# Gated stage of a two-layer encoder trunk: the mixing product regrouped, its banks reassigned, and four additions moved ahead

### What is the reference?

```python
def gmlp_mixer(h, w_in, v_gain, w_s, b_s, w_out):
    uv = jax.nn.gelu(h @ w_in)
    u, v = jnp.split(uv, 2, axis=-1)
    v = rms_norm(v, v_gain)
    v = v.reshape(bsz, nb, SGU_BLOCK, SGU_GROUPS, SGU_GROUP_DIM)
    w = w_s * mask.astype(w_s.dtype)[None]
    v = jnp.einsum('gpq,bnqgc->bnpgc', w, v) + b_s.T[None, None, :, :, None]
    y = u * v.reshape(bsz, seq, GMLP_HIDDEN)
    return y @ w_out

def reference(...):
    for i in range(DEPTH):                 # DEPTH = 2
        hn = rms_norm(x, norm_mix_g[i])
        if i % N_MIXERS == 0:
            x = x + gmlp_mixer(hn, ...)
        else:
            x = x + chunk_attention(hn, ...)
        hn = rms_norm(x, norm_ffn_g[i])
        x = x + swiglu(hn, ...)
    return rms_norm(x, final_g)
```

### What does the change do?

The mixing product now takes the high and the low part of the weights w_s side by side as one operand of 256 columns: one matmul of v's high part with both, and one of v's low part with the high part alone, added to the first 128 columns. The results lie in the four PSUM banks 4 to 7, two for each of the two channel tiles, and VectorE takes them up in two passes, the second in place. u is always made in bank 1 (in the first group's start also in bank 3), GELU waits for u alone and not for the mixing, and the next u waits for GELU. The down part rotates over banks 0, 2 and 3. VectorE makes the group's first two additions ahead of the last event's multiplication, and two more between it and the low part. In the last group the spread of the norm comes behind two of the down part's first shares.

```diff
--- before.py
+++ after.py
@@ -204,8 +204,22 @@
         y_lo = sb("y_lo", d_at + 8 * KB, [P, 2, SEQ], F32R)
         mixed = sb("mixed", ring_at, [P, HALF])
         ws_raw = sb("ws_raw", ring_at + 2 * KB, [P, P])
-        ws_hi = sb("ws_hi", ring_at + 2 * KB + 512, [P, P], F32R)
-        ws_lo = sb("ws_lo", ring_at + 3 * KB, [P, P], F32R)
+        ws_parts = sb("ws_parts", ring_at + 2 * KB + 512, [P, 2 * P], F32R)
+        ws_hi, ws_lo = ws_parts[:, 0:P], ws_parts[:, P:2 * P]
+        mix = [t[:, :].rearrange("p (t n) -> p t n", t=4) for t in (scores, probs_t)]
+
+
+
+        def u_bank(start, f):
+            return bank[3] if start and f == 1 else bank[1]
+
+        def g_free(last, d):
+
+            used = [e for e in range(d) if g_at(last, e) == g_at(last, d)]
+            return used[-1] + 1 if used else 0
+
+        def g_at(last, d):
+            return 4 + (d - KT) % 3 if last and d >= KT else (0, 2, 3)[d % 3]
         bs = sb("bs", ring_at + 3 * KB + 512, [P, P])
         v_raw = [sb(f"v_raw{i}", ring_at + 4 * KB + 4 * KB * i, [P, 4, GDIM]) for i in range(NH2)]
         v_hi = [sb(f"v_hi{i}", ring_at + 12 * KB + 4 * KB * i, [P, 4, GDIM], F32R) for i in range(NH2)]
@@ -246,6 +260,7 @@
         ws_in, ws_masked, ws_hi_done, ws_lo_done = sem("ws_in"), sem("ws_masked"), sem("ws_hi_done"), sem("ws_lo_done")
         vs_hi, vs_lo = sem("vs_hi"), sem("vs_lo")
         mix_done = sem("mix_done")
+        u_done = sem("u_done")
 
         class Hidden:
 
@@ -313,6 +328,10 @@
 
 
         norm_bank = bank[7]
+
+        def mean_bank(n, h):
+
+            return bank[3] if (n, h) == (1, 0) else norm_bank
 
         def down_bank(phase, d):
 
@@ -781,7 +800,7 @@
 
                 pe.wait_ge(acc_done, 7 * (NH2 * n + h) + 7)
                 for t in range(HALF // P):
-                    mm = pe.matmul(norm_bank[:, t:t + 1], tmp[0][:, t * P:(t + 1) * P], ones[:, 0:1], start=True, stop=True)
+                    mm = pe.matmul(mean_bank(n, h)[:, t:t + 1], tmp[0][:, t * P:(t + 1) * P], ones[:, 0:1], start=True, stop=True)
                 mm.then_inc(mean_done, 1)
 
             def spread(n, h):
@@ -823,10 +842,9 @@
                 def share(h, n, f):
                     d = 8 * h + n
                     slot = per - 2 + f
-                    phase = phase_of(False, last)
                     if f == 0:
-                        ge(pe, s.added, it * 16 + down_free(phase, d))
-                    product(bank[down_bank(phase, d)][:, :], w(slot, n * P, (n + 1) * P),
+                        ge(pe, s.added, it * 16 + g_free(last, d))
+                    product(bank[g_at(last, d)][:, :], w(slot, n * P, (n + 1) * P),
                             (hi[:, f, toks(h)], lo[:, f, toks(h)]), f == 0, f == 1, s.down if f == 1 else None)
 
                 def down(h, ahead=0):
@@ -838,6 +856,9 @@
                         pe.wait_ge(s.lo, it * 4 + (2 * h + 1))
                     for n in range(ahead):
                         share(h, n, 0)
+                    if ahead:
+                        pe.wait_ge(mix_done, it * 8 + 8)
+                        spread(norm + 1, 0)
                     pe.wait_ge(s.lo, it * 4 + (2 * h + 2))
                     for n in range(KT):
                         for f in range(2 if n >= ahead else 0):
@@ -860,27 +881,32 @@
                         mean(norm + 1, 0)
                     hooks = {3: ((KT - 1, mean_0),)}
                     make(3)
-                    spread(norm + 1, 0)
-                    down(1, ahead=3)
+                    down(1, ahead=2)
 
             def gmlp_event(it, h, f, s, hooks):
+
+                start = isinstance(it, int) and it == 0 and h == 0
 
                 def u(f):
                     pe.wait_ge(v_gelu, (CB - 1) * BLOCKS + 2 * f + 2)
-                    project([bank[2 * f + 1][:, :]], f, it * 4 + (B_G + f), h, 0, None, hooks)
-
-                start = isinstance(it, int) and it == 0 and h == 0
+                    if not start:
+                        pe.wait_ge(s.act, it * 4 + (2 * h + f))
+                    project([u_bank(start, f)[:, :]], f, it * 4 + (B_G + f), h, 0, u_done, hooks)
+
                 if not start:
                     u(f)
                 elif f == 0:
                     u(0)
                     u(1)
+                pe.wait_ge(v_gelu, CB * BLOCKS)
                 pe.wait_ge(vs_lo, it * 8 + (4 * h + 4))
                 pe.wait_ge(ws_lo_done, it + 1)
                 ch = slice(f * P, (f + 1) * P)
+                ge(pe, mix_done, it * 8 + 2 * (2 * h + f) - 2)
                 for t in range(4):
-                    product(bank[2 * f][:, t * P:(t + 1) * P], (v_hi[h][:, t, ch], v_lo[h][:, t, ch]),
-                            (ws_hi[:, :], ws_lo[:, :]), True, True, s.mm if t == 3 else None)
+                    pe.matmul(mix[f][:, t, :], v_hi[h][:, t, ch], ws_parts[:, :], start=True, stop=True, skip_group_check=True)
+                    mm = pe.matmul(mix[f][:, t, 0:P], v_lo[h][:, t, ch], ws_hi, start=False, stop=True, skip_group_check=True)
+                mm.then_inc(s.mm, 1)
 
             def ffn(name, norm):
                 s = hid[name]
@@ -1207,7 +1233,7 @@
 
             def std(n, h):
                 act.wait_ge(mean_done, NH2 * n + h + 1)
-                act.activation(std_col[:, :], norm_bank[:, 0:HALF // P], ACT.Sqrt, bias=eps[:, 0:1], scale=1.0 / D
+                act.activation(std_col[:, :], mean_bank(n, h)[:, 0:HALF // P], ACT.Sqrt, bias=eps[:, 0:1], scale=1.0 / D
                                ).then_inc(std_done, 1)
 
             def copy_rstd(n, h):
@@ -1279,12 +1305,14 @@
                         load_v(it + 1, h)
                 act.wait_ge(ws_masked, it + 1)
                 ge(act, s.mm, it * 4)
-                act.activation(ws_hi[:, :], ws_raw[:, :], ACT.Copy).then_inc(ws_hi_done, 1)
+                act.activation(ws_hi, ws_raw[:, :], ACT.Copy).then_inc(ws_hi_done, 1)
 
                 def event(j):
                     f = j % 2
-                    act.wait_ge(s.mm, it * 4 + (j + 1))
-                    act.activation(atmp[f][:, :], bank[2 * f + 1][:, :], ACT.Gelu_apprx_tanh).then_inc(s.act, 1)
+                    act.wait_ge(u_done, it * 4 + (j + 1))
+                    ge(act, s.full, it * 4 + (j - 1))
+                    act.activation(atmp[f][:, :], u_bank(isinstance(it, int) and it == 0 and j < 2, f)[:, :], ACT.Gelu_apprx_tanh
+                                   ).then_inc(s.act, 1)
                     hi_of_event(s, it, j, y_hi)
                     if f == 1 and not last:
                         v_his(it + 1, j // 2)
@@ -1623,20 +1651,21 @@
                 dve.wait_ge(v_ssq, it * 8 + 8)
                 dve.tensor_tensor(ssq[:, :], ssq[:, :], ssq_part[:, :], ALU.add).then_inc(v_sum, 1)
 
-            def split_product(s, it, j, lo, hi_part, in1, up):
+            def split_product(s, it, j, lo, hi_part, in1, up, between):
 
                 h, f = divmod(j, 2)
                 ge(dve, s.lo, it * 4 + (j - 1))
                 dve.tensor_tensor(full[f][:, :], up, in1, ALU.mult).then_inc(s.full, 1)
+                between()
                 dve.wait_ge(s.hi, it * 4 + (j + 1))
                 dve.tensor_tensor(lo[:, f, toks(h)], full[f][:, :], r32(hi_part[:, f, toks(h)]),
                                   ALU.subtract).then_inc(s.lo, 1)
 
-            def adds(s, it, phase):
+            def adds(s, it, last):
                 def add(h, n):
                     d = 8 * h + n
                     dve.wait_ge(s.down, it * 16 + (d + 1))
-                    dve.tensor_tensor(x[:, n, toks(h)], bank[down_bank(phase, d)][:, :], x[:, n, toks(h)],
+                    dve.tensor_tensor(x[:, n, toks(h)], bank[g_at(last, d)][:, :], x[:, n, toks(h)],
                                       ALU.add).then_inc(s.added, 1)
                 return add
 
@@ -1652,18 +1681,22 @@
                 dve.wait_ge(ws_in, (it + 1) * 32)
                 dve.memset(ws_raw[CHUNK:P, 0:CHUNK], 0.0).then_inc(ws_masked, 1)
                 dve.wait_ge(ws_hi_done, it + 1)
-                dve.tensor_tensor(ws_lo[:, :], ws_raw[:, :], r32(ws_hi[:, :]), ALU.subtract).then_inc(ws_lo_done, 1)
-
-                def event(j):
+                dve.tensor_tensor(ws_lo, ws_raw[:, :], r32(ws_hi), ALU.subtract).then_inc(ws_lo_done, 1)
+
+                def event(j, before=lambda: None, between=lambda: None):
                     f = j % 2
                     dve.wait_ge(s.mm, it * 4 + (j + 1))
                     ge(dve, s.full, it * 4 + j)
                     g_col = vgain[:, 2 * it + f:2 * it + f + 1] if isinstance(it, int) else vgain[:, bass.ds(it * 2 + f, 1)]
-                    dve.scalar_tensor_tensor(tiled(mixed[:, :]), tiled(bank[2 * f][:, :]), g_col,
+                    dve.scalar_tensor_tensor(tiled(mixed[:, :]), mix[f][:, :, 0:P], g_col,
                                              bs[:, None, :].broadcast_to([P, 4, P]), ALU.mult, ALU.add).then_inc(mix_done, 1)
```

(21 more changed lines are left out.)

### What does the profiler show before the change?

The page is one execution under the profiler, slowest core; times in us unless marked ns, Lnnn a source line. Parts: engine busy times, 40 slices in busy tenths (PEclk is TensorE's granted clock), DMA queues, the critical chain, the costliest instruction groups (busy, mean ns, idle before and its releaser), DMA issues. The chain is left out here.

```text
span 2651.2 us, 35441 instructions
## 1 busy us (share of the span) xinstructions
PE 2520.0 (95%) x11808; PEld 2081.7 (79%) x11808; DVE 1364.3 (51%) x2279; ACT 746.3 (28%) x1378; POOL 1295.5 (49%) x1020
## 2 busy tenths in 40 slices
PE   6999999999999999999879999999889999999997
PEld 5887888887788888888767777777767888888886
DVE  6215555557544343333766666676675344433336
ACT  3112111124211111111365555655642111111113
POOL 3323332223777777777311122221125877776776
PEclk9999999999999999999989999999989999999998
DMA  3323221211111111111100011111001111111111
GB/s 125 115 80 108 73 75 53 70 34 44 52 48 47 55 56 63 47 47 48 58 24 27 34 42 42 42 40 35 18 35 44 56 47 47 49 55 63 55 48 64
DMA packets 62730, 143.55 MB, mean 54 GB/s; under 512 B 6448, under 2 KB 16832, under 8 KB 59856
## 3 DMA queue, kind: packets, MB, share of 16 engines
q1 hardware_dynamic: 45136, 119.71, 13.8%
q10 hardware_dynamic: 17536, 23.07, 2.5%
HBM read 130.13 MB, written 12.63 MB: 54 GB/s over the span
## 5 line engine op out<-in xcount | busy, mean ns | idle before, releaser
L548 POOL TENSOR_SCALAR w_hi<-raw 128x1024 fp32r<-128x1024 f32 x80 | 89.7, 1121 | 863.3 <-PE bank L753 584.8
L581 POOL TENSOR_SCALAR a_hi<-raw_block 128x512 fp32r<-128x512 f32 x256 | 176.5, 689 | 391.1 <-PE bank L753 282.5
L1689 DVE TENSOR_TENSOR tmp<-bank,tmp 128x512 f32<-128x512 f32 x116 | 80.2, 692 | 544.7 <-PE bank L753 544.7
L584 POOL TENSOR_TENSOR a_lo<-raw_block,a_hi 128x512 fp32r<-128x512 f32 x256 | 349.2, 1364 | 20.5
L1306 ACT ACTIVATE tmp<-bank 128x512 f32<-128x512 f32 x116 | 69.6, 600 | 711.2 <-PE bank L753 711.2
L751 PE MATMUL bank<-T_hi,a_hi 128*128 128x512 f32 x672 | 261.8, 390 | 2.1 <-POOL a_hi L581 1.0
L753 PE MATMUL bank<-T_hi,a_lo 128*128 128x512 f32 x672 | 261.5, 389 | 0.0
L752 PE MATMUL bank<-T_lo,a_hi 128*128 128x512 f32 x672 | 261.5, 389 | 0.0
L751 PE MATMUL bank<-B_hi,a_hi 128*128 128x512 f32 x576 | 224.6, 390 | 0.0
L753 PE MATMUL bank<-B_hi,a_lo 128*128 128x512 f32 x576 | 224.2, 389 | 0.0
L752 PE MATMUL bank<-B_lo,a_hi 128*128 128x512 f32 x576 | 224.1, 389 | 0.0
(11 more groups left out here) (193 smaller groups left out, 6278.5 us busy)
## 6 DMA issues: line engine op xcount, KB each, us to landing
raw_block<-f_blocks_in SPq DMA_DIRECT2D x176, 256.0 KB, 2.6
raw<-w_units_in SPq DMA_DIRECT2D x80, 512.0 KB, 3.2
d_raw<-f_down_in SPq DMA_DIRECT2D x22, 1024.0 KB, 4.7
v_raw<-v_scratch ACTq DMA_DIRECT2D x16, 512.0 KB, 4.1
bias<-rel_scratch ACTq DMA_DIRECT2D x8, 640.0 KB, 3.7
x<-x_t_in SPq DMA_DIRECT2D x16, 256.0 KB, 6.6
v_scratch<-atmp ACTq DMA_DIRECT2D x16, 256.0 KB, 2.6
v_scratch<-full ACTq DMA_DIRECT2D x16, 256.0 KB, 2.5
```

The costliest lines, as they stand in the source:

```text
L548: pool.tensor_scalar(w_hi[slot][:, :], raw[r][:, :], 1.0, 1.0, ALU.mult, ALU.mult).then_inc(w_split, 1)
L581: pool.tensor_scalar(out, full, 1.0, 1.0, ALU.mult, ALU.mult).then_inc(made, 1)
L584: pool.tensor_tensor(out, full, r32(hi), ALU.subtract).then_inc(made, 1)
L1689: dve.tensor_tensor(dst, src[:, :], dst, ALU.add).then_inc(w.cadd, 1)
```

### How long did it take before?

| | |
|---|---|
| time, median of 3 (lowest to highest) | 2645.15 us (2643.34 to 2646.51) |
| the profiled execution's own time; its span | 2652.98 us; 2651.2 us |
| busy share TensorE, VectorE, ScalarE, GpSimd | 95%, 51%, 28%, 49% |
| mixing events (first to last read of the mixed v) | 225.2 to 597.8 us, 32 |
| VectorE's read of a mixed bank (L1662) | 32 x 0.75 us |
| matmuls of the down part (512 columns) in the trace, one behind another | start at 340.86, 341.10, 341.32, 341.55 us |
| TensorE's waits from 215 to 660 us | 7 waits, 6.8 us; one of 0.2 us for an addition of this stage (L1639) |

### What was expected?

TensorE, busy for 47.00 of 47.00 us in a whole group, was taken to bound the gated stage. 2645 us less 13.5 us for the product plus 1 us of waits gave 2632.6 us; likeliest 2632.5, range 2626 to 2640 us.

### Faster or slower?

New time over old: 0.9981, so close to no change.

The changed kernel takes 2641.82 us in the median of 20 executions (2633.81 to 2646.74); the kernel before, timed with it, 2646.59 us (20 executions, 2643.03 to 2652.90). The ratio is 0.9981 with a 95% interval of 0.9974 to 0.9988: 4.8 us faster, between 3.2 and 6.9 us. Timed again on another occasion the same kernel took 2641.20 us against 2647.19 us, ratio 0.9976 (0.9967 to 0.9985), 6.0 us faster. So it is faster, by less than half of what was forecast.

A forecast was written before the change was run, and what follows sets the result against it.

The forecast's parts named there:

- The product's term: Mixing events on TensorE: four 256-column and four 128-column matmuls replace twelve of 128, saving 0.42 us each, 13.5 us over 32.
- 24 us of work on an idle engine: VectorE's added pass per mixing event, 0.75 us each, 24 us in all, claimed to fit in its idle time.
- GELU's 0.60 us fits behind the mixing's 0.94 us: Single bank for u: GELU starts with u's end and runs during the mixing, with about 0.1 us to spare.
- the allowance of 1 us in all for short waits: Whole kernel: 1 us added to the forecast time for all short waits.
- the three down banks: Down part: three banks leave two products, 2.7 us, for each addition of 0.7 us.
- The early additions: VectorE: four early additions fit in front of the low part, wanted only after eight products, 10.9 us.
- The other side: Gated stage: 18 us of waits outdo the 13.5 us saved, kernel ends at 2650 us; no separate chance given.
- late GELUs: Handovers from GELU: GELU and its semaphore arrive 0.4 us late at 24 of them, costing 10 us.
- stalls in the three banks: Down part: the three banks stall each of 8 groups for about 1 us, 8 us in all.

### Why was the prediction wrong?

The prediction was 2632.5 us, 12.6 us faster, from 13.5 us saved by the product and 1 us of short waits. The direction came out; the size, 4.8 us (6.0 us when timed again), did not, and the time, 2641.82 us, lies above its range of 2626 to 2640 us. It started from 2645 us for the kernel before, which took 2646.59 us when timed with the changed one; that explains none of the missing gain.

**The main cause of the measured outcome** is a gain and a loss in one stage. The mixing product with 256 columns and two matmuls for three gains 11.5 us: with only banks and order changed the kernel took 2647.04 us, with the new product added and two banks kept for u 2635.54 us. Putting every u into the one bank then costs 5.7 us: 2635.54 to 2641.20 us. The sum is 6 us faster than the kernel before (2647.19 us). The other way round it is the same: with the old product put back alone, and the single bank kept, the kernel took 2652.63 and 2649.86 us in two sets of executions, slower than the kernel before by 5.4 and 2.7 us.

**The product's term** was 13.5 us, from 0.115 us between starts of 128-column matmuls and 0.12 us for 256 columns. As a saving that was right: an undisturbed event went from 1.288 to 0.872 us, 0.416 us, 32 times 13.3 us. It was right with some luck, as both events were reckoned 0.07 us too long (1.36 and 0.94 us) and the errors cancel; by its own rate the old event would have been 12 times 0.115, 1.38 us. Put onto the kernel with banks and order alone, the product gains 1.84 us in each of the six middle groups (49.12 to 47.28 us), which is more than 4 times 0.416, since the first 512-column matmuls behind each event also start some 0.04 us earlier in all. It is lost in part at the two ends. The first group gains only 0.47 us, since TensorE waits there for VectorE: the second pass and the shorter events before it make that wait 1.43 us and not 0.23. The last group is 0.57 us longer, since the second pass delays the last low part, for which TensorE waits 2.3 us and not 1.0, and 0.77 us come back at the start of the next stage. 24 us of work on an idle engine were free in the middle, not where the pipeline fills and drains. From the first mixing matmul to the first product behind the norm's spread in the feed-forward stage the traces give 11.7 us. Another 1.6 us lie just behind that point, where every trace with the old product has a stretch of low clock and no trace with the new one has it. That the traces then give 13.3 us, the figure of the 32 events, is chance: the losses at the ends and the gain by the clock were in no term of the prediction.

**The step that failed** is the sentence that GELU's 0.60 us fits behind the mixing's 0.94 us with 0.1 us to spare, and with it the allowance of 1 us in all for short waits. By the traces the single bank costs 5.7 us (399.88 to 405.57 us from the first mixing matmul to the first product behind the spread in the feed-forward stage), in three parts:
- Six middle groups, 0.41 us each, 2.5 us. At the first event the last matmul of u started at 264.51, GELU ran from 265.01 to 265.61, and the next u came at 265.86, 0.31 us after the last mixing matmul instead of 0.06. The event was 0.872 us, shorter than the 0.94 reckoned, and GELU with its hand-overs on both sides took more than the event. That is 0.26 us; most of the other 0.15 us lies in the first 512-column matmuls behind the three other events, where the next u follows with hardly any margin (its first start is followed by the next after 0.31 us, with two banks after 0.29). With the old product the single bank costs nothing in these groups (49.12 us with it and without): a mixing of 1.288 us covers the GELU. Margins of 0.1 us cannot be read off rows whose matmul ends are modelled.
- The first group, 2.9 us. In the order of ScalarE the second GELU stands behind y_hi, the high part of y, of the first event, so with one bank the third u waits for VectorE's whole chain: 2.73 us instead of 1.43. The prediction looked at a group in the middle and took it for all eight. That is 1.3 us; most of the rest, 1.4 us, is clock. Behind the wait the granted clock was 0.78, with matmul starts 0.43 us apart (1.2 GHz) for six matmuls and then 0.23 us (2.4 GHz), while with the two banks it stayed at 1.00. The kernel before had 0.81 at that place too, so against it the clock is no loss of the change, only a gain that the single bank missed in these traces. The Trainium skill, page "TensorE: Matmul & The Clock Gate", section "What's actually happening", says that a gate passes a share of the clock's pulses by how busy the engine has been; the trace agrees.
- The last group, 0.3 us.

**Right:** the three down banks cost nothing. The 96 matmuls of a down part take 21.83 us, before 21.91 us, and VectorE idles 0.4 to 0.7 us ahead of most additions (7.4 us in 13 waits in a middle group), so it is TensorE that it waits for. The early additions fit in front of the low part. With banks and order alone changed the kernel took 2647.04 us against 2647.14 us. These parts were tested together only; in the traces the new order costs 0.2 us in the last group, where the last low part is waited for 1.0 us and not 0.2.

**The other side** named in the prediction, late GELUs and stalls in the three banks together, was half there: the GELUs cost what they were feared to cost only in part, the stalls did not come.

**What stays open.** In the traces the changed kernel is 8.3 us faster from the first mixing matmul to the end of the stage, and 9.1 us if the low clock just behind it is counted (440.5 to 431.4 us), but the medians moved by 4.8 and 6.0 us. A part is chance of the traced executions: the two of the kernel before took 2652.98 and 2648.24 us, above its medians (2646.6 to 2647.2), the two of the kernel after 2638.12 and 2639.00 us, below its own (2641.8 and 2641.2). A part seems to be clock: over all executions timed together the mean granted clock is 0.9879 before and 0.9874 after; the share of the clock that is missing, times the 2641 us, is an estimated 1.5 us with a standard error of 0.8 us. For the kernel with banks and order alone it is 0.9871 against 0.9879, an estimated 2.1 us, which fits its stage being 2.3 us shorter in the trace and its median 0.1 us. Where in an execution the changed kernel spends this time is not shown, and the rest is unexplained: outside the stage, profiled executions of one kernel differ by more (the first mixing at 223.66 and 219.35 us in two traces of the kernel before).

### What carries over to other kernels?

When a PSUM bank is given away to make a product cheaper, price the bank as well: list every write that now waits for a reader, with the reader's place in its engine's queue, and do so for the first and the last pass of the loop too. A shorter piece of work also shortens the cover for what ran beside it; here a mixing of 1.29 us hid a GELU that one of 0.87 us did not. Idle stretches can cost more than their length where the clock falls behind them (here a wait 1.3 us longer went with 1.4 us of clock), and two profiled spans are compared stage by stage, between the same instructions and with the clock of each stretch beside it, before any of their difference is put down to the change.

### What did the runs show of the hardware that was not expected?

A 256-column fp32r matmul and one of 128, alternating, start 0.23 us apart as a pair, while two of 128 take 0.22 us: the second half of the columns was nearly free. The weight loads between them start 0.11 us apart too, so at 128 columns they may set the pace; that was not tested. The first matmul of 128 columns behind a longer one is followed after only 0.06 us (263.08 to 263.14 in the kernel with two banks for u). For 512 columns the starts are 0.227 us apart. The Trainium skill, page "TensorE: Matmul & The Clock Gate", section "Back-to-back issue gap", gives about 81 ns for 128 columns and 131 ns for 512 in a stream; here, for fp32r, they were 112 and 227 ns, and the measurement decides.
